# Softmax numerators written to SBUF, five convolution taps moved, and one weight product moved behind the layer-norm sum, in a fused three-block fp32 kernel

## The chip, the cores and the metric

The kernel runs on one core of one Trainium2 chip. The metric is device time in microseconds, the median of several executions. All operands are fp32. One launch computes three model blocks in a row for one sequence of 256 tokens.

## What is computed

The first block is a state-space mixer, then latent attention with 16 heads ("MLA"). The second block has sparse attention with 8 heads in 2 groups ("NSA") beside a causal convolution of 31 taps with a layer norm; both are gated and added. A gated feed-forward layer and a small gated addition follow. Cut to the parts that the change touches:

```python
# MLA, for each of 16 heads
s = q @ k.T * scale                      # 256 x 256, causal
p = softmax(s); o = p @ v
# NSA, for each head j of 4 and group g of 2: two attentions, "selected" and "window",
# which for 256 tokens are both causal over all keys
p = softmax(q @ k.T); o += gate * (p @ v)
# beside it
c = causal_dwconv(c, conv_w, conv_b)     # 31 taps, 512 channels
c = silu(layernorm(c, g, b))             # mean over the 512 channels
y_b = c @ w_conv_out + b_conv_out
ga, gb = sigmoid(zm)                     # 16 "merge gates" of 128 channels
```

## The kernel before, in words

Activations lie feature-major: 128 channels on the partitions, 256 tokens along the free axis. Every weight is streamed once from HBM in slabs of eight 128x128 blocks (SyncE issues the loads). ScalarE copies a slab to `wh` (L1032) and GpSimd subtracts to get the rest `wl` (L528, 128x1024, two SBUF inputs and an SBUF output). Each block of a projection (`project`, L547) is then three matmuls (L576 to L578), accumulated over the blocks; the result goes to one of three PSUM banks and is fetched by VectorE or ScalarE.

The order of the work is written out by hand for each engine, and semaphores join the engines. An engine runs its own list strictly in order; a wait at its head holds everything behind it.

MLA loop: for head `hd` TensorE runs the projections of head `hd+2`, transposes the probabilities of head `hd+1` (`prob_transpose`), computes the scores of `hd+2` (`scores`) and the values of `hd`. VectorE takes the row maximum (`mla_max`), ScalarE the exponential (`prob`, L1200), which writes over the scores in PSUM and sums the rows, and VectorE divides (`prob_scale`, L1753: a reciprocal, then two `tensor_scalar` of 128 and 256 columns from PSUM to `pn` in SBUF).

NSA loop: 16 units `x`, with the same steps: `unit_scores`, `nsa_max`, `nprob` (L1319), `nprob_scale` (L1928), `unit_transpose`, `nprob_evac`, `unit_accumulate`. `nprob_scale` writes its reciprocal into spare columns of the PSUM bank, multiplies it by the gates into `nrr`, and scales two pieces into `npn`. In between stand the merge gates (`project("mgN")`, 24 matmuls each), the convolution's output products `ybN`, and the 8 gates' evacuations.

The convolution's 128 steps (`conv31`; 31 taps and one bias for each of four channel tiles) run on VectorE between other work and are all issued before `cmp_centre(0)`. `conv_mean` (L887) waits for all of them, then sums `ccv` over the channels on TensorE with eight matmuls; `conv_centre` on VectorE subtracts the mean; ScalarE squares.

Around the entry of the NSA loop (L956 to L964) TensorE's list is: scores of the compressed attention, scores of unit 0, gate `mg2`, scores of unit 1, gate `mg3`, `cmp_transpose(0)` (waits for VectorE's `cmp_weights(0)`), `conv_mean`, `unit_transpose(0)`, and the loop. In the text below the last two gates before the loop are called by their places in `GATES_BEFORE`: gate 6 (`mg2`) and gate 7 (`mg3`).

Of the kernel before, what the change touches and what calls it, by code (L numbers as in the profile page):

```python
# [18 lines left out]
P = 128  # L19
T = 256  # L20
TB = T // P
# [225 lines left out]
def build(nc, slabs_dram, vec_dram, const_dram, x_dram, p_dram, out_dram):  # L247
# [5 lines left out]
    with ctx:  # L253
# [163 lines left out]
        def sem(name):  # L417
            if name not in sems:
                sems[name] = ctx.enter_context(nc.semaphore(name))
            return sems[name]  # L420

        def wait(eng, name, value):

            if value > 0:
                eng.wait_ge(sem(name), value)
# [118 lines left out]
        def _(pe):  # L544
            seen = [0]

            def project(name, hi, lo, ready=None):  # L547

                project_part(name, hi, lo, 0, jobs[name].kt, ready)
# [233 lines left out]

            def scores(hd):
                wait(pe, "act_evac", freed[jobs[f"qn{hd}"].out][1])
                wait(pe, "prob_norm", hd - 1)
                o = PS_S[hd % 2]
                e, i = hd % 2, hd // 2
                if hd == 0:
                    wait(pe, "decayed", SSM_H)  # L790
                    wait(pe, "rope_out", 9)
                for b in range(TB):
                    cols = slice(0, P) if b == 0 else slice(P, 3 * P)
                    q_, nk = slice(b * P, (b + 1) * P), (b + 1) * P
                    nc.tensor.matmul(o[:, cols], qn[:, hd % 2, q_], kn[:, hd % 2, 0:nk], start=b == 0, stop=False,  # L795
                                     skip_group_check=True)
                    nc.tensor.matmul(o[:, cols], qr[:, i, q_], kr[:, e, 0:nk], start=False, stop=False,  # L797
                                     skip_group_check=True)
                    d = o[:, 0:P] if b == 0 else o[:, 2 * P:3 * P]
                    ins = nc.tensor.matmul(d, ident_b[:], mask_s[:], start=False, stop=True, skip_group_check=True)  # L800
                ins.then_inc(sem("score"), 1)
# [85 lines left out]
            def conv_mean():  # L887

                pe.wait_ge(sem("conv_tap"), CONV_CT * (CONV_TAPS + 1))
                for k in range(CONV_CT):  # L890
                    ins = nc.tensor.matmul(conv_avg, ones[:], ccv[:, k, :], start=k == 0, stop=k == CONV_CT - 1)
                ins.then_inc(sem("ln_sum"), 1)
# [10 lines left out]

            def unit_scores(x):
                j, g, ty = x // 4, x // 2 % 2, x % 2
                wait(pe, "nprob_norm", x - 1)
                if x == 0:
                    for n in ("nq3", "ks", "kw"):
                        wait(pe, "dve_evac", freed[jobs[n].out][1])
                    wait(pe, "masks", 2)  # L910
                if x == 0:
                    wait(pe, "prob_norm", MLA_H)
                o, key = PS_S[x % 2], (ksT, kwT)[ty]
                for b in range(TB):
                    cols = slice(0, P) if b == 0 else slice(P, 3 * P)
                    nc.tensor.matmul(o[:, cols], nq[:, j, b * P:(b + 1) * P], key[:, g, 0:(b + 1) * P],  # L916
                                     start=b == 0, stop=False, skip_group_check=True)
                    d = o[:, 0:P] if b == 0 else o[:, 2 * P:3 * P]
                    ins = nc.tensor.matmul(d, ident_b[:], mask_n[:], start=False, stop=True, skip_group_check=True)
                ins.then_inc(sem("nscore"), 1)  # L920

            def unit_transpose(x):
                j, g, ty = x // 4, x // 2 % 2, x % 2
                wait(pe, "nprob_norm", x + 1)
                wait(pe, "nprob_tr_read", x)
                if x == 0:
                    wait(pe, "vc_read", 1)
                for c in range(3):
                    ins = nc.tensor.transpose(PS_TR[:, c * P:(c + 1) * P], npn[:, x % 2, c * P:(c + 1) * P], ident)
                ins.then_inc(sem("nprob_tr"), 1)  # L930
# [26 lines left out]
            unit_scores(0)  # L957
            project(f"mg{GATES_BEFORE[6]}", u, u_lo)
            unit_scores(1)
            project(f"mg{GATES_BEFORE[7]}", u, u_lo)  # L960
            cmp_transpose(0)
            conv_mean()
            unit_transpose(0)
            for x in range(NSA_UNITS):  # L964
                j = x // 4
# [45 lines left out]
        def _(act):  # L1011
# [187 lines left out]

            def prob(hd):  # L1200
                act.wait_ge(sem("max"), hd + 1)
                o, s = PS_S[hd % 2], (MLA_D + MLA_R) ** -0.5
                for b, c in enumerate((slice(0, P), slice(P, 3 * P))):
                    ins = nc.scalar.activation(o[:, c], o[:, c], ACT.Exp, bias=nm[:, hd % 2, b:b + 1], scale=s,
                                               accum_out=rs[:, hd % 2, b:b + 1])
                ins.then_inc(sem("prob"), 1)

# [110 lines left out]

            def nprob(x):  # L1319
                act.wait_ge(sem("nmax"), x + 1)  # L1320
                o = PS_S[x % 2]
                for b, c in enumerate((slice(0, P), slice(P, 3 * P))):
                    ins = nc.scalar.activation(o[:, c], o[:, c], ACT.Exp, bias=nnm[:, x % 2, b:b + 1],
                                               scale=-1.0, accum_out=nrs[:, x % 2, b:b + 1])
                ins.then_inc(sem("nprob"), 1)

# [87 lines left out]
        def _(dve):  # L1414
# [338 lines left out]
            def prob_scale(hd):  # L1753

                dve.wait_ge(sem("prob"), hd + 1)
                link(nc.vector.reciprocal(rr[:, hd % 2, :], rs[:, hd % 2, :]))
                wait(dve, "prob_tr", hd - 1)
                ts(pn[:, hd % 2, 0:P], PS_S[hd % 2][:, 0:P], rr[:, hd % 2, 0:1], None, ALU.mult)
                ts(pn[:, hd % 2, P:3 * P], PS_S[hd % 2][:, P:3 * P], rr[:, hd % 2, 1:2], None, ALU.mult)\
                    .then_inc(sem("prob_norm"), 1)  # L1760

            mla_max(0)
# [117 lines left out]
            for n in GATES_BEFORE[1:3]:  # L1880
                take_gate(n)
                conv31(6)
            conv31(21)
            take_gate(GATES_BEFORE[3])
            dve.wait_ge(sem("cmp_hid_hi"), 1)
            tt(hgl[:], PS_TR[:, 0:2 * P].rearrange("p (n c) -> p n c", n=2), hgh[:].bitcast(f32), ALU.subtract)\
# [41 lines left out]
            def nprob_scale(x):  # L1928

                j, g, ty = x // 4, x // 2 % 2, x % 2  # L1930
                dve.wait_ge(sem("nprob"), x + 1)
                bank = PS_S[x % 2]
                inverse = bank[:, 3 * P:3 * P + TB]
                link(nc.vector.reciprocal(inverse, nrs[:, x % 2, :]))
                col = (1 + ty) * 8 + g * NSA_J + j
                link(tt(nrr[:, x % 2, :], inverse, gates[:, :, col], ALU.mult))
                wait(dve, "nprob_tr", x - 1)
                ts(npn[:, x % 2, 0:P], bank[:, 0:P], nrr[:, x % 2, 0:1], None, ALU.mult)
                ts(npn[:, x % 2, P:3 * P], bank[:, P:3 * P], nrr[:, x % 2, 1:2], None, ALU.mult)\
                    .then_inc(sem("nprob_norm"), 1)  # L1940

            def cmp_centre(j):
# [19 lines left out]
            take_gate(GATES_BEFORE[6])  # L1962
            cmp_weights(0)
            nprob_scale(0)
            nsa_max(1)
            take_gate(GATES_BEFORE[7])
            nprob_scale(1)
            conv_centre()
            for x in range(NSA_UNITS):
                j = x // 4  # L1970
                if x + 2 < 16:
                    nsa_max(x + 2)
                if x % 4 == 0 and j:
                    cmp_weights(j)
                if x == 2:
                    conv_silu()
                if x + 2 < NSA_UNITS:
                    nprob_scale(x + 2)
                if x in CONV_BETWEEN:
                    n = CONV_BETWEEN[x]  # L1980
                    o = output(f"yb{n}")

                    wait(dve, "merge_gate", len(GATES_BEFORE) + sum(u < x for u in GATES_BETWEEN))
                    stt(mt[:, n, :], o[:, 0:T], v("b_co", n), gm[:, 8 + n, :], ALU.add, ALU.mult).then_inc(sem("dve_evac"), 1)
                if x in GATES_BETWEEN:
                    take_gate(GATES_BETWEEN[x])
                if x == 0:
                    inverse_root(n_ln)
                elif x == 1:
                    norm_tiles(n_ln)  # L1990
                    conv_bias()
                elif x == 2:
                    conv_low()
                if x % 4 == 3:
                    if j + 1 < NSA_J:
                        cmp_centre(j + 1)
                    dve.wait_ge(sem("natt_hi"), j + 1)
                    tt(onl[:, j, :], PS_Y[:, 0:T], onh[:, j, :].bitcast(f32), ALU.subtract).then_inc(sem("natt_lo"), 1)
# [199 lines left out]
```

## Time and profile before

| | us |
|---|---|
| median of 3 executions | 897.84 |
| the three | 896.16, 897.84, 897.91 |
| the profiled execution, its time | 896.16 |
| the profiled execution, its span | 894.4 |
| TensorE busy | 865.7 (97%) |
| GpSimd busy | 624.8 (70%) |
| VectorE busy | 540.4 (60%) |
| ScalarE busy | 484.6 (54%) |

Times in the rows are microseconds from the start of the span. In a timeline a line can stand for several like instructions in a row (x4); the last field in brackets is the idle time of the engine just before, and who ended it. Matmuls overlap in the pipeline, so their distance from start to start is what they cost.

### The profile page before, as it was taken

Reading aid. Unit: us, or ns where it says so; the run is one execution under the profiler, and the core shown is the slowest. Engines: PE = TensorE matmul, PEld = TensorE weight load, DVE = VectorE, ACT = ScalarE, POOL = GpSimd, SP = SyncE. Lnnn points to the kernel's source line nnn. Section 1 sums busy time; section 2 is a strip of 40 time slices with the busy share of each in tenths; the row PEclk is TensorE's granted clock in tenths of the full one; section 3 lists DMA queues with packets and bytes.
Section 4 is the critical chain, followed back from the end, with each engine's and each line's share of the span. In section 5 each row is a group of like instructions: output and inputs, shape, how many; then the busy total and the mean of one; then the engine's idle time right before and its main releaser. Section 6 shows DMA issues by size and latency. Waiting matters only on the chain.

```text
span 894.4 us, 18249 instructions
## 1 busy us (share of the span) xinstructions
PE 865.7 (97%) x7027; PEld 831.6 (93%) x7027; DVE 540.4 (60%) x1553; ACT 484.6 (54%) x919; POOL 624.8 (70%) x280
## 2 busy tenths in 40 slices
PE   7999999999999899999999999999999999999995
PEld 7999988889998799999999989888999999999995
DVE  5998757773244444445358998765556666641165
ACT  6655475654456455566545467765554444554351
POOL 3899756655987355556959798353776888889680
PEclk8999999999999999999999999999999999999997
DMA  8677632332775234343746567332555656567611
GB/s 324 176 215 223 196 112 84 93 92 75 224 208 158 91 119 121 110 127 119 215 137 193 170 202 214 95 101 90 148 174 169 189 185 189 184 190 219 184 48 48
DMA packets 38534, 138.85 MB, mean 155 GB/s; under 512 B 4272, under 2 KB 4272, under 8 KB 38448
## 3 DMA queue, kind: packets, MB, share of 16 engines
q1 hardware_dynamic: 38448, 137.69, 50.6%
q8 instruction: 56, 0.92, 0.4%
q14 instruction: 30, 0.25, 0.1%
HBM read 136.63 MB, written 1.05 MB: 154 GB/s over the span
## 4 chain that ended last, share of the span: by engine, by line
PE 75%; DVE 5%; POOL 4%; ACT 2%; issue 2%; DVEq 0%; ACTq 0%
PE ps L576 20%; PE ps L577 20%; PE ps L578 20%; POOL wl L528 4%; PE ps L916 1%; PE ps L795 1%; PE ps L621 1%; PE ps L797 1%; PE ps L940 1%; PE ps L603 1%; PE ps L817 1%; ACT wh L1032 1%; PE ps L770 1%; PE ps L809 1%; PE ps L703 1%
## 5 line engine op out<-in xcount | busy, mean ns | idle before, releaser
L528 POOL TENSOR_TENSOR wl<-raw,wh 128x1024 fp32r<-128x1024 f32 x254 | 609.1, 2423 | 228.8 <-ACT wh L1032 228.4
L576 PE MATMUL ps<-uh,wh 128*128 128x256 f32 x1248 | 353.7, 283 | 7.2 <-DVE ul L1524 3.7
L577 PE MATMUL ps<-ul,wh 128*128 128x256 f32 x1248 | 349.5, 280 | 0.0
L578 PE MATMUL ps<-uh,wl 128*128 128x256 f32 x1248 | 349.0, 280 | 0.0
L1032 ACT ACTIVATE wh<-raw 128x1024 fp32r<-128x1024 f32 x256 | 265.0, 1055 | 90.2 <-PE ps L578 86.7
L576 PEld LDWEIGHTS ps<-uh,wh 128*128 128x128 f32 x1248 | 235.6, 189 | 12.1 <-DVE ul L1524 3.9
L577 PEld LDWEIGHTS ps<-ul,wh 128*128 128x128 f32 x1248 | 235.6, 189 | 0.0
L578 PEld LDWEIGHTS ps<-uh,wl 128*128 128x128 f32 x1248 | 235.2, 188 | 0.0
L1682 DVE TENSOR_TENSOR h<-ps,h 128x256 f32<-128x256 f32 x32 | 13.6, 425 | 110.1 <-PE ps L578 109.9
L577 PE MATMUL ps<-ffl,wh 128*128 128x256 f32 x176 | 49.3, 280 | 0.0
L576 PE MATMUL ps<-ffh,wh 128*128 128x256 f32 x176 | 49.1, 279 | 0.0
L578 PE MATMUL ps<-ffh,wl 128*128 128x256 f32 x176 | 49.1, 279 | 0.0
L1589 DVE SCALAR_TENSOR_TENSOR ps<-cpad,vec,ps 128x256 f32<-128x256 f32 x120 | 48.7, 481 | 0.1
L1488 DVE TENSOR_TENSOR fraw<-ps,late 128x256 f32<-128x256 f32 x44 | 18.4, 421 | 38.8 <-PE ps L578 38.7
L1589 DVE SCALAR_TENSOR_TENSOR ps<-sraw,vec,ps 128x256 f32<-128x256 f32 x96 | 38.9, 475 | 0.0
L1589 DVE SCALAR_TENSOR_TENSOR ps<-fraw,vec,ps 128x256 f32<-128x256 f32 x88 | 38.1, 480 | 0.0
L576 PE MATMUL ps<-ogh,wh 128*128 128x256 f32 x128 | 36.1, 282 | 0.0
L576 PE MATMUL ps<-ynh,wh 128*128 128x256 f32 x128 | 36.1, 282 | 0.0
L577 PE MATMUL ps<-ogl,wh 128*128 128x256 f32 x128 | 35.8, 280 | 0.0
L578 PE MATMUL ps<-ynh,wl 128*128 128x256 f32 x128 | 35.8, 280 | 0.0
L578 PE MATMUL ps<-ogh,wl 128*128 128x256 f32 x128 | 35.7, 279 | 0.0
L577 PE MATMUL ps<-ynl,wh 128*128 128x256 f32 x128 | 35.7, 279 | 0.0
(362 smaller groups left out, 1754.9 us busy)
## 6 DMA issues: line engine op xcount, KB each, us to landing
raw<-slabs SPq DMA_DIRECT2D x256, 512.0 KB, 3.9
h<-x_fm SPq DMA_DIRECT2D x4, 256.0 KB, 6.2
out_fm<-outb SPq DMA_DIRECT2D x4, 256.0 KB, 2.2
cst<-shape_consts SPq DMA_DIRECT2D x1, 768.0 KB, 8.6
vec<-vectors SPq DMA_DIRECT2D x1, 303.5 KB, 4.2
pin<-p_fm SPq DMA_DIRECT2D x1, 256.0 KB, 4.2
```

The source lines that it names most:

```text
L528: nc.gpsimd.tensor_tensor(wl[:, s % PART_RING, :], raw[:, s % RAW_RING, :], wh[:, s % PART_RING, :].bitcast(f32), ALU.subtract).then_inc(s ...
L576: nc.tensor.matmul(res, w_h, a_h, start=first, stop=False)
L577: nc.tensor.matmul(res, w_h, a_l, start=False, stop=False)
L578: ins = nc.tensor.matmul(res, w_l, a_h, start=False, stop=last)
L603: ins = nc.tensor.matmul(PS_M[:, n.col + c:n.col + c + 1], src[:, b * P:(b + 1) * P], ones[:, 0:1], start=n.summed or k == g * per, stop=n ...
L621: ins = nc.tensor.matmul(n.rstd[:, b * P:(b + 1) * P], n.root[:, b:b + 1].broadcast_to([P, P]), ident, start=True, stop=True)
L703: nc.tensor.matmul(o[:, 0:T], xdt[:, j % 2, 0, e, :], m[:, 0:T], start=True, stop=False)
L770: nc.tensor.matmul(PS_TR[:, 0:T], swap, rx[:, i % 2, :], start=True, stop=True)\
L1032: nc.scalar.activation(wh[:, s % PART_RING, :], raw[:, s % RAW_RING, :], ACT.Copy)\
L1488: tt(dst, o[0:rows, 0:T], late[0:rows, :], ALU.mult).then_inc(sem("dve_evac"), 1)
L1589: return stt(dst, src, w, dst, ALU.mult, ALU.add)
L1682: tt(h[:, k, :], o[:, 0:T], h[:, k, :], ALU.add).then_inc(sem("dve_evac"), 1)
```

## The change

Four things are done. (1) The exponentials of both attentions write to `pn` and `npn` in SBUF in place of the scores in PSUM; the scaling works in place there; the reciprocal of NSA is kept in `nrr` in SBUF. ScalarE takes over VectorE's wait for the transposes of two units before. (2) `scores` and `unit_scores` wait for the exponential of two units before (`prob`, `nprob`) instead of for its scaling. (3) Five of the 128 convolution steps are issued later on VectorE: after `nprob_scale(0)`. (4) On TensorE gate 7 stands behind `cmp_transpose(0)` and `conv_mean` instead of ahead of them, and its fetch on VectorE behind `conv_centre`.

```diff
 def scores(hd):                                   # TensorE
-    wait(pe, "prob_norm", hd - 1)
+    wait(pe, "prob", hd - 1)
 def unit_scores(x):
-    wait(pe, "nprob_norm", x - 1)
+    wait(pe, "nprob", x - 1)
     if x == 0:
-        wait(pe, "prob_norm", MLA_H)
+        wait(pe, "prob", MLA_H)
...
 unit_scores(1)
-project(f"mg{GATES_BEFORE[7]}", u, u_lo)
 cmp_transpose(0)
 conv_mean()
+project(f"mg{GATES_BEFORE[7]}", u, u_lo)
 unit_transpose(0)
...
 def prob(hd):                                     # ScalarE
     act.wait_ge(sem("max"), hd + 1)
+    wait(act, "prob_tr", hd - 1)
-        ins = nc.scalar.activation(o[:, c], o[:, c], ACT.Exp, ...
+        ins = nc.scalar.activation(pn[:, hd % 2, c], o[:, c], ACT.Exp, ...
 def nprob(x):
     act.wait_ge(sem("nmax"), x + 1)
+    wait(act, "nprob_tr", x - 1)
-        ins = nc.scalar.activation(o[:, c], o[:, c], ACT.Exp, ...
+        ins = nc.scalar.activation(npn[:, x % 2, c], o[:, c], ACT.Exp, ...
...
 def prob_scale(hd):                               # VectorE
-    wait(dve, "prob_tr", hd - 1)
-    ts(pn[:, hd % 2, 0:P], PS_S[hd % 2][:, 0:P], rr[:, hd % 2, 0:1], None, ALU.mult)
-    ts(pn[:, hd % 2, P:3 * P], PS_S[hd % 2][:, P:3 * P], rr[:, hd % 2, 1:2], None, ALU.mult)\
+    ts(pn[:, hd % 2, 0:P], pn[:, hd % 2, 0:P], rr[:, hd % 2, 0:1], None, ALU.mult)
+    ts(pn[:, hd % 2, P:3 * P], pn[:, hd % 2, P:3 * P], rr[:, hd % 2, 1:2], None, ALU.mult)\
         .then_inc(sem("prob_norm"), 1)
...
-conv31(21)
+conv31(16)
 take_gate(GATES_BEFORE[3])
...
 def nprob_scale(x):
-    bank = PS_S[x % 2]
-    inverse = bank[:, 3 * P:3 * P + TB]
-    link(nc.vector.reciprocal(inverse, nrs[:, x % 2, :]))
+    link(nc.vector.reciprocal(nrr[:, x % 2, :], nrs[:, x % 2, :]))
-    link(tt(nrr[:, x % 2, :], inverse, gates[:, :, col], ALU.mult))
-    wait(dve, "nprob_tr", x - 1)
-    ts(npn[:, x % 2, 0:P], bank[:, 0:P], nrr[:, x % 2, 0:1], None, ALU.mult)
-    ts(npn[:, x % 2, P:3 * P], bank[:, P:3 * P], nrr[:, x % 2, 1:2], None, ALU.mult)\
+    link(tt(nrr[:, x % 2, :], nrr[:, x % 2, :], gates[:, :, col], ALU.mult))
+    ts(npn[:, x % 2, 0:P], npn[:, x % 2, 0:P], nrr[:, x % 2, 0:1], None, ALU.mult)
+    ts(npn[:, x % 2, P:3 * P], npn[:, x % 2, P:3 * P], nrr[:, x % 2, 1:2], None, ALU.mult)\
         .then_inc(sem("nprob_norm"), 1)
...
 cmp_weights(0)
 nprob_scale(0)
+conv31(len(taps))
 nsa_max(1)
-take_gate(GATES_BEFORE[7])
 nprob_scale(1)
 conv_centre()
+take_gate(GATES_BEFORE[7])
```

## Rows read from the trace of the kernel before

**Rows 1.** What TensorE waited for: releaser, us in total, times, longest
```profile
PE ps L576 <- DVE ul L1524: 3.7, 1, 3.7
...
PE ps L809 <- DVE pn L1759: 1.5, 1, 1.5
```

**Rows 2.** Windows: us, busy of PE, PEld, DVE, ACT, POOL, clock, DMA, GB/s
```profile
312.00:405.00 93.00, 93.00 (x735) 89.64 (x734) 42.73 (x129) 53.89 (x139) 50.40 (x22) 1.00 0.40 120
556.00:630.00 74.00, 74.00 (x549) 63.84 (x548) 46.52 (x163) 45.21 (x126) 33.15 (x14) 1.00 0.33 99
9.00:12.00 3.00, 3.00 (x15) 3.00 (x16) 2.47 (x7) 3.00 (x8) 0.00 (x0) 0.50 1.02 423
```

**Rows 3.** TensorE's timeline at the entry of the NSA loop
```profile
551.22 0.36 PE L576 MATMUL ps<-uh,wh 128*128 128x256 f32 x1
...
554.13 0.27 PE L947 MATMUL ps<-cst,cpn 128*128 128x128 f32 x1
...
555.97 0.49 PE L929 MATMUL ps<-cst,npn 128*128 128x128 f32 x3
```

**Rows 4.** VectorE's timeline there: two convolution steps, then the softmax work
```profile
548.22 0.87 DVE L1807 TENSOR_SCALAR ccv<-ps,vec 128x256 f32<-128x256 f32 x2
...
552.41 0.29 DVE L1958 TENSOR_TENSOR cpn<-cpn,ps 128x128 f32<-128x128 f32 x1
...
552.82 0.16 DVE L1936 TENSOR_TENSOR nrr<-ps,gates 128x2 f32<-128x2 f32 x1
```

**Rows 5.** Groups by line and form: count, busy us, mean ns, idle before
```profile
L1759 DVE TENSOR_SCALAR pn<-ps,rr 128x256 f32<-128x256 f32 x16 | 7.6, 476 | 0.0
```

**Rows 6.** A line with all tensors in SBUF: duration ns min/median/max, starts
```profile
L1904 DVE TENSOR_SCALAR sq<-sq,vec x4: 340/341/559, 569.6 to 570.6; 128x256 f32<-128x256 f32 x4
```

**Rows 7.** Timeline of such instructions beside GpSimd's subtractions
```profile
22.33 2.40 DVE L1550 TENSOR_SCALAR sp<-sp,vec 32x256 f32<-32x256 f32 x1
15.14 9.45 POOL L528 TENSOR_TENSOR wl<-raw,wh 128x1024 fp32r<-128x1024 f32 x4 [14.70 <-ACT wh L1032]
17.27 0.31 DVE L1543 TENSOR_TENSOR gain<-vec 128x8 f32<-128x8 f32 x1
490.79 6.50 DVE L1854 TENSOR_TENSOR cx<-ce,vec 128x120 f32<-128x120 f32 x8
490.95 4.83 POOL L528 TENSOR_TENSOR wl<-raw,wh 128x1024 fp32r<-128x1024 f32 x2 [0.41 <-ACT wh L1032]
```

**Rows 8.** GpSimd's timeline: loop entry, around units 6, 7 and 10
```profile
544.85 9.45 POOL L528 TENSOR_TENSOR wl<-raw,wh 128x1024 fp32r<-128x1024 f32 x4
...
585.35 2.40 POOL L528 TENSOR_TENSOR wl<-raw,wh 128x1024 fp32r<-128x1024 f32 x1 [3.31 <-ACT wh L1032]
588.17 4.70 POOL L528 TENSOR_TENSOR wl<-raw,wh 128x1024 fp32r<-128x1024 f32 x2 [0.42 <-ACT wh L1032]
599.77 4.71 POOL L528 TENSOR_TENSOR wl<-raw,wh 128x1024 fp32r<-128x1024 f32 x2 [6.90 <-ACT wh L1032]
```

**Rows 9.** VectorE's timeline in units 6, 7 and 10
```profile
585.17 0.35 DVE L1938 TENSOR_SCALAR npn<-ps,nrr 128x128 f32<-128x128 f32 x1
589.13 0.16 DVE L1936 TENSOR_TENSOR nrr<-ps,gates 128x2 f32<-128x2 f32 x1
601.33 0.16 DVE L1936 TENSOR_TENSOR nrr<-ps,gates 128x2 f32<-128x2 f32 x1
```

**Rows 10.** TensorE's timeline: the transposes of units 6, 7 and 10
```profile
586.81 0.49 PE L929 MATMUL ps<-cst,npn 128*128 128x128 f32 x3
590.42 0.38 PE L929 MATMUL ps<-cst,npn 128*128 128x128 f32 x2
603.68 0.49 PE L929 MATMUL ps<-cst,npn 128*128 128x128 f32 x3
```

**Rows 11.** MLA loop, one of 14 like heads: scaling, and GpSimd's next
```profile
345.63 0.35 DVE L1758 TENSOR_SCALAR pn<-ps,rr 128x128 f32<-128x128 f32 x1
346.73 4.73 POOL L528 TENSOR_TENSOR wl<-raw,wh 128x1024 fp32r<-128x1024 f32 x2 [2.38 <-ACT wh L1032]
```

More of the change, by code:

```diff
@@ L1201, in prob @@
                 act.wait_ge(sem("max"), hd + 1)
+                wait(act, "prob_tr", hd - 1)
                 o, s = PS_S[hd % 2], (MLA_D + MLA_R) ** -0.5
                 for b, c in enumerate((slice(0, P), slice(P, 3 * P))):
-                    ins = nc.scalar.activation(o[:, c], o[:, c], ACT.Exp, bias=nm[:, hd % 2, b:b + 1], scale=s,
+                    ins = nc.scalar.activation(pn[:, hd % 2, c], o[:, c], ACT.Exp, bias=nm[:, hd % 2, b:b + 1], scale=s,
                                                accum_out=rs[:, hd % 2, b:b + 1])
@@ L1320, in nprob @@
                 act.wait_ge(sem("nmax"), x + 1)
+                wait(act, "nprob_tr", x - 1)
                 o = PS_S[x % 2]
                 for b, c in enumerate((slice(0, P), slice(P, 3 * P))):
-                    ins = nc.scalar.activation(o[:, c], o[:, c], ACT.Exp, bias=nnm[:, x % 2, b:b + 1],
+                    ins = nc.scalar.activation(npn[:, x % 2, c], o[:, c], ACT.Exp, bias=nnm[:, x % 2, b:b + 1],
                                                scale=-1.0, accum_out=nrs[:, x % 2, b:b + 1])
```

## Prediction

> **What bounds the kernel now.** I read the waits of TensorE first, because it is busy for 97% of the span. There the reader is to see how short the list is: the longest single wait is 3.7 us at the start, and of the softmax work only one shows, 1.5 us for the first MLA head's `pn` [rows 1]. Then the windows: in 93.00 us of the MLA loop and 74.00 us of the NSA loop TensorE is busy for all of them at a granted clock of 1.00 [rows 2]. So in both loops nothing that VectorE or ScalarE does ends last. Time can be won there only by taking work from TensorE, which this change doesn't do, and any wait that it puts on TensorE is added in full, as nothing later waits for another engine long enough to take it back. Last I read the timelines around the moved pieces, for when each input is ready and when TensorE asks for it.
>
> **Waits that change their semaphore: 0.** `scores(hd+2)` now waits for the exponential of `hd`, not for its scaling. But TensorE's list has `prob_transpose(hd+1)` ahead of it, which waits for the scaling of `hd+1`, a later event than either; in the NSA loop `unit_transpose(x)` stands ahead of `unit_scores(x+2)` in the same way. The wait is met before and after. ScalarE's new wait for the transposes of two units before is met too: the row maximum that it waits for needs scores that TensorE issues behind those transposes. If it were not, the slab copies behind it on ScalarE would be late, then GpSimd, then TensorE.
>
> **The scaling in SBUF: shorter, but no longer alone.** The 256-column scaling from PSUM takes 476 ns [rows 5], one with source and result in SBUF 341 ns at the median [rows 6]. I take 0.13 us off, and half, 0.07, off the 128-column one: 0.20 us a head or unit. Of 32 such gains TensorE sees one, at the first MLA head, where it waits [rows 1]: -0.2 us. An exponential that writes to SBUF I cost at 0; hidden in the loops, it could show only at that first head.
>
> The same kind of instruction has another price. One of the four in [rows 6] took 559 ns: it was issued while GpSimd subtracted. One of 32x256 took 2.40 us, and ended at 24.73, when GpSimd's run of four (15.14 + 9.45 = 24.59) was over [rows 7]. A product of only 8 columns with both inputs in SBUF took 0.31 us beside that run; its first subtraction ends at about 17.50 and the product at 17.58. And eight products that would take 0.35 us or less each took 6.50 us beside two subtractions of 2.4 us [rows 7]: the two engines took turns, one product, one subtraction, and again. So an instruction of VectorE with everything in SBUF (a `tensor_scalar`, or two SBUF inputs) waits for the subtraction that runs, and a waiting subtraction goes ahead of the next one. Bounds for one such instruction: 0.13 us less than now, 2.4 us more. The old scaling (PSUM source) and the old `nrr` product (reciprocal in PSUM) had no such partner. So the question is where they meet.
>
> The Trainium skill ("SBUF — State Buffer", Who interferes with whom) says that the pair of ports which both engines use is locked for a whole instruction by whichever issues first, and it names a two-input SBUF instruction and the fast form of `tensor_scalar` as users of it. By that rule unit 6 below, where GpSimd asks 0.02 us ahead, would be lost and cost 1.3 us more than I put into the sum.
>
> In the MLA loop they don't meet: the scaling starts at 345.63 and would be done by 346.2, and GpSimd starts at 346.73 [rows 11]; all 14 heads of the loop repeat this, since ScalarE makes GpSimd's next input only after the exponential. Cost 0.
>
> **The loop entry, where most of it is.** Now gate 7 runs from 551.22 to 554.13 [rows 3], and its 2.91 us cover VectorE's softmax of the compressed attention. After the change nothing stands between the scores of unit 1 and `cmp_transpose(0)`, which waits for a weight product that ends at 552.41 + 0.29 = 552.70 [rows 4]. TensorE is free at about 551.2: a wait of 1.5 us. The transpose takes 0.1, and then `conv_mean` waits for all 128 steps, the last five of which VectorE now does behind `nprob_scale(0)`. There the `nrr` product would start at 552.82 [rows 4], while GpSimd's run of four lasts until 544.85 + 9.45 = 554.30 [rows 8]. Held until then, it ends at 554.45; the two scalings start at 554.5 and 554.7, the five steps at 554.95. Two bias steps take 0.87 us and one about 0.48 [rows 4, 5], so a step adds 0.39, and five take 4 x 0.39 + 0.48 = 2.04: done at 557.0. TensorE was free at 552.9: a wait of 4.1 us. Together 5.6 us. As a check: mean and transpose take 555.97 - 554.13 = 1.84 us now [rows 3]; 557.0 + 1.7 for the mean alone + 2.9 for gate 7 = 561.6 for the transposes of unit 0, against 555.97. Without the meeting of the product and GpSimd the five steps would end at 555.5 and the sum of waits be 4.1; that is the low end.
>
> The five steps bring nothing where they leave: VectorE's next pieces wait for TensorE's gates, and the counts of steps between the later gate fetches stay the same. Nor does anything behind `conv_mean` suffer more: gate 7 and gate 4 now cover the centring, the squares and the fetches. Of what is moved, gate 7's fetch and its tanh come behind `conv_centre`, but nothing reads that gate before the merge.
>
> **The clock.** A wait of 3.7 us at the start [rows 1] was followed by a stretch at granted clock 0.50, the lower level of 1.2 GHz: 15 matmuls in 3.00 us [rows 2], where gate 7's 24 take 2.91 [rows 3]. Two waits of 5.6 us with one transpose between them look like that start. If some 5 us of work run at 0.50, they cost 5 x (1 - 0.121 / 0.200) = 2.0 us. Bounds 0 and 2.4; I take 2.0, as the idle time is longer than the one that I can see did it.
>
> **Meetings inside the NSA loop.** Unit 7: the product at 589.13 [rows 9] falls into GpSimd's pair of subtractions from 588.17, the first of which ends at 590.52 [rows 8]. The product then passes, the second subtraction takes its turn until about 593.0, and the scalings end at about 593.6. TensorE asks at 590.42 [rows 10]: 3.2 us. Unit 10: product at 601.33, the pair from 599.77 ends at 604.5 [rows 8], the scalings at 605.1, TensorE asks at 603.68: 1.5 us. Unit 6: the first scaling starts at 585.17, the second would at 585.37, and GpSimd is ready at 585.35 [rows 8, 9]: a tie. Lost, it costs until 588.1 against 586.81 [rows 10], 1.3 us; I leave it at 0. The other units either miss GpSimd or have more than 2 us to spare. If the two engines didn't take turns, unit 7 would cost 0.7 and unit 10 nothing.
>
> **Sum.** 5.6 + 2.0 + 3.2 + 1.5 - 0.2 = 12.1 us. The profiled execution took 896.16 (span 894.4 and 1.76 around it), the fastest of the three; the sum on it is 908.3. The median lies 1.7 higher; I add half of that and predict 909.0.
>
> **Rivals.** (B) Only the order counts: the in-place instructions meet nothing that matters, because the short product or the pointer form doesn't wait, or because the phases slip. For it: overlaps of 0.1 us decide in places. Against it: [rows 7]. Waits of 4.1 - 0.2: 900.1, or 900.9 with the same half; with the clock's 2.0, 902.9. Chance 0.2. (C) More meetings: unit 6 loses its tie (+1.3), which pushes unit 7's product into the next subtraction as well (+1), and a wait of some 4 us there lowers the clock a second time (+2): 913.3. Chance 0.12. (D) It gets faster, because the softmax chains (maximum, exponential, scaling, transpose) bind both loops after all: 32 x 0.20 = 6.4 off, 4.1 on, 894.7. It decides from the point where the chains' gain passes the entry's 4.1, at 21 of 32 heads and units. Against it stand the 93.00 of 93.00 and 74.00 of 74.00 in [rows 2]; chance 0.04. (E) The new order isn't felt, as the waits at the entry close elsewhere: within 0.2% of 897.8 (about what a measurement of this kernel can tell from no change), 0.04. The forecast has 0.6.
>
> **Numbers.** The range goes from B's lower case, 900.5, to 914. Faster by over 0.2%: 0.04; within: 0.04; slower: 0.92.
>
> **What would show it.** In the profile after: TensorE's waits have a new line of some 1.5 us at L947 for `cpn` and one of about 4 us at `conv_mean` for `ccv`; right behind it a window at clock 0.50; the in-place scalings at 0.27 and 0.34 us, but a few of them, or of the `nrr` products, at 1 to 2.5 us, each ending with a subtraction of GpSimd; a wait at the transposes of units 7 and 10; the MLA loop's 93.00 us unchanged. The forecast is wrong if the wait at `conv_mean` is under 2 us, if no small product takes over 0.2 us, or if the MLA loop gets shorter.

## The result and the profile after

| | before | after |
|---|---|---|
| median, us | 897.5 (4 runs) | 912.35 (4 runs) |
| lowest to highest | 896.16 to 897.91 | 911.56 to 913.31 |
| profiled execution: time, span | 896.16, 894.4 | 910.75, 909.0 |

The profiled execution of after is not among the four. The changed kernel is slower: 1.0163 times the time before, 95% interval 1.0150 to 1.0175, which is 14.9 us. The two profiled spans differ by 14.6 us, so the traces hold nearly the whole of it.

The head of the page of after. The instruction counts are those of before:

```profile
span 909.0 us, 18249 instructions
PE 871.5 (96%) x7027; PEld 835.2 (92%) x7027; DVE 544.1 (60%) x1553; ACT 484.8 (53%) x919; POOL 624.6 (69%) x280
PEclk9999999999999999999999998999999999999997
```

TensorE is busy 5.8 us longer with the same 7027 matmuls, and the row of its clock has an 8 in the slice from 545 to 568 us. The rest is idle time. What TensorE of after waited for (releaser, us in total, times, longest):

```profile
...
PE ps L929 <- DVE npn L1937: 4.2, 2, 3.4
PE ps L891 <- DVE ccv L1808: 3.7, 1, 3.7
...
PE ps L576 <- DVE ul L1526: 2.7, 1, 2.7
PE ps L947 <- DVE cpn L1956: 1.3, 1, 1.3
PE ps L809 <- DVE pn L1760: 1.3, 1, 1.3
```

Against [rows 1], the first, second and fourth line are new; the third is the wait at the start, 3.7 before; the last is the wait of the first MLA head, down from 1.5. The entry of the NSA loop as TensorE of after has it (start, us, work; in brackets the idle time before), to be read against [rows 3]:

```profile
552.10 0.22 PE L919 MATMUL ps<-mask_n,ident_b 128*128 128x128 bf16 x1
553.65 0.33 PE L947 MATMUL ps<-cst,cpn 128*128 128x128 f32 x1 [1.33 <-DVE cpn L1956]
557.72 3.78 PE L891 MATMUL ps<-ccv,ones 128*128 128x256 f32 x8 [3.74 <-DVE ccv L1808]
560.94 0.70 PE L576 MATMUL ps<-uh,wh 128*128 128x256 f32 x1
...
564.18 0.49 PE L929 MATMUL ps<-cst,npn 128*128 128x128 f32 x3
...
602.32 0.89 PE L929 MATMUL ps<-cst,npn 128*128 128x128 f32 x3 [3.44 <-DVE npn L1937]
...
618.13 0.55 PE L929 MATMUL ps<-cst,npn 128*128 128x128 f32 x3 [0.76 <-DVE npn L1937]
```

VectorE of after at the same place, and then in units 6 and 7:

```profile
553.31 0.29 DVE L1956 TENSOR_TENSOR cpn<-cpn,ps 128x128 f32<-128x128 f32 x1
553.51 0.16 DVE L1933 RECIPROCAL nrr<-nrs 128x2 f32<-128x2 f32 x1
553.70 1.42 DVE L1935 TENSOR_TENSOR nrr<-nrr,gates 128x2 f32<-128x2 f32 x1
...
556.79 0.87 DVE L1808 TENSOR_SCALAR ccv<-ps,vec 128x256 f32<-128x256 f32 x2
...
592.49 2.51 DVE L1937 TENSOR_SCALAR npn<-npn,nrr 128x256 f32<-128x256 f32 x1
...
598.20 1.44 DVE L1935 TENSOR_TENSOR nrr<-nrr,gates 128x2 f32<-128x2 f32 x1
599.68 2.33 DVE L1936 TENSOR_SCALAR npn<-npn,nrr 128x128 f32<-128x128 f32 x1
601.92 0.34 DVE L1937 TENSOR_SCALAR npn<-npn,nrr 128x256 f32<-128x256 f32 x1
```

GpSimd of after, around the entry, then in units 6, 7 and 10:

```profile
541.00 14.10 POOL L528 TENSOR_TENSOR wl<-raw,wh 128x1024 fp32r<-128x1024 f32 x6
...
592.47 2.37 POOL L528 TENSOR_TENSOR wl<-raw,wh 128x1024 fp32r<-128x1024 f32 x1 [3.13 <-ACT wh L1032]
597.25 4.67 POOL L528 TENSOR_TENSOR wl<-raw,wh 128x1024 fp32r<-128x1024 f32 x2 [2.40 <-ACT wh L1032]
612.99 2.36 POOL L528 TENSOR_TENSOR wl<-raw,wh 128x1024 fp32r<-128x1024 f32 x1 [11.07 <-ACT wh L1032]
615.53 2.40 POOL L528 TENSOR_TENSOR wl<-raw,wh 128x1024 fp32r<-128x1024 f32 x1 [0.18 <-ACT wh L1032]
```

Read the last two fences together. The product of two columns, 0.16 us of work, starts at 553.70 and ends at 555.12; GpSimd's run ends at 541.00 + 14.10 = 555.10. In unit 7 the product ends at 599.64, where the second subtraction of the pair has just started (599.58); the scaling behind it then takes 2.33 us and ends at 602.01, when the pair has ended at 601.92. One instruction of VectorE passes at each end of a subtraction.

Windows of after, in the columns of [rows 2]: the MLA loop, the stretch from `conv_mean` to the end of gate 7, and the stretch behind unit 7's wait.

```profile
312.00:405.00 93.00, 93.00 (x735) 89.65 (x734) 40.22 (x129) 53.88 (x142) 50.21 (x22) 1.00 0.40 118
557.60:564.20 6.60, 6.48 (x33) 5.76 (x34) 3.12 (x9) 2.97 (x9) 2.38 (x1) 0.71 0.18 50
602.20:605.60 3.40, 3.28 (x11) 2.17 (x12) 2.26 (x9) 1.29 (x5) 0.00 (x0) 0.52 0.51 192
```

The MLA loop: VectorE's work fell from 42.73 to 40.22 us, TensorE's 93.00 us stayed. Behind both waits the granted clock is down. Over the 6.60 us it is 0.71 on average: 0.50, the lower level, from 557.6 to 561.0, and 0.94 from 561.0 to 564.2. Over the 3.40 us behind unit 7 it is 0.52.

The starts of the transposes of each unit in the two traces give the sum step by step:

| transposes of | before, us | after, us | later by | new at this step |
|---|---|---|---|---|
| first MLA head | 308.1 | 309.0 | 0.9 | 0.9: differences over the first 300 us, less 0.2 at this head |
| unit 0 | 555.97 | 564.18 | 8.2 | 7.3: the entry |
| unit 5 | 583.08 | 591.18 | 8.1 | -0.1 |
| unit 6 | 586.81 | 595.05 | 8.2 | 0.1 |
| unit 7 | 590.42 | 602.32 | 11.9 | 3.7: the wait at `npn` |
| unit 8 | 595.89 | 609.42 | 13.5 | 1.6: the low clock behind it |
| unit 10 | 603.68 | 618.13 | 14.5 | 0.9 |
| unit 15 | 624.61 | 639.22 | 14.6 | 0.2 |

### The profile page after: what moved, and what is told of

It reads as the page before. It is cut to its first block, busy times and chain, and to the rows that moved or that the text cites. A ratio compares the mean times of both kernels' runs of the same rounds, so it can differ in the third digit from the quotient of the medians.

```text
span 909.0 us, 18249 instructions
## 1 busy us (share of the span) xinstructions
PE 871.5 (96%) x7027; PEld 835.2 (92%) x7027; DVE 544.1 (60%) x1553; ACT 484.8 (53%) x919; POOL 624.6 (69%) x280
## 4 chain that ended last, share of the span: by engine, by line
PE 70%; DVE 7%; POOL 4%; ACT 3%; issue 3%; DVEq 0%; ACTq 0%
PE ps L576 20%; PE ps L577 19%; PE ps L578 19%; POOL wl L528 4%; PE ps L795 1%; PE ps L621 1%; PE ps L797 1%; PE ps L603 1%; PE ps L817 1%; ACT wh L1032 1%; PE ps L916 1%; PE ps L940 1%; DVE npn L1937 1%; PE ps L770 1%; PE ps L809 1%
## 5 line engine op out<-in xcount | busy, mean ns | idle before, releaser
L1684 DVE TENSOR_TENSOR h<-ps,h 128x256 f32<-128x256 f32 x32 | 13.6, 424 | 110.2 <-PE ps L578 109.9
```

What stands on the lines that cost most here:

```text
L1684: tt(h[:, k, :], o[:, 0:T], h[:, k, :], ALU.add).then_inc(sem("dve_evac"), 1)
```

## The experiments

Each was run beside the kernel before on the same chip; "over" means over that kernel's median there (897.4, 897.9 and 897.6 us in the three groups). A diff is against after unless it says otherwise.

### The two halves apart

`e1_sbuf_only`: the SBUF form with the old order.

```diff
-cmp_transpose(0); conv_mean(); project(f"mg{GATES_BEFORE[7]}", u, u_lo)
+project(f"mg{GATES_BEFORE[7]}", u, u_lo); cmp_transpose(0); conv_mean()
-conv31(16)
+conv31(21)
-conv31(len(taps))                 # behind nprob_scale(0); take_gate(7) back too
```

> The changed kernel with the order of before: gate 7 ahead of cmp_transpose(0), all 128 convolution steps ahead of cmp_centre(0). Exponentials and scalings in SBUF stay. Theory (turns with GpSimd): the entry of the NSA loop costs nothing (the product is still held to about the end of GpSimd's run, but gate 7 covers it); unit 7 costs 3.2 to 3.7 us and a low clock behind it 0 to 1.6, unit 10 0.8 to 1.5, the first MLA head gives 0.2 back: 4 to 6.5 us over the kernel before, about 902.5. Rival (only the order counts): 0, about 897.3.

Measured 905.34 us, 1.0092 [1.0075, 1.0109], 8.0 over, which is more than expected. Three waits at the transposes instead of two; unit 6 is the third:

```profile
PE ps L929 <- DVE npn L1937: 5.7, 3, 3.4
```

GpSimd and VectorE of this kernel in unit 6; GpSimd starts 0.01 us ahead:

```profile
587.63 2.36 POOL L528 TENSOR_TENSOR wl<-raw,wh 128x1024 fp32r<-128x1024 f32 x1 [3.09 <-ACT wh L1032]
587.64 2.49 DVE L1937 TENSOR_SCALAR npn<-npn,nrr 128x256 f32<-128x256 f32 x1
```

Unit 6 cost 1.7 us here (from the starts, as in the table), unit 7 3.7, the clock behind it 1.6, unit 10 0.9. So the SBUF form alone costs 8 us and gives back 0.2.

`e2_order_only`: the kernel before with the tap move and gate 7's move alone.

> The kernel before with the new order alone: gate 7 behind conv_mean, five steps behind nprob_scale(0); exponentials in PSUM, scaling from PSUM, reciprocal in PSUM. Theory: waits of 1.5 us and, as nothing holds the product, 2.7 to 2.9 us at conv_mean; the clock may fall (0 to 2.0): 4.2 to 6.2 us over the kernel before, about 902. No small product over 0.2 us, no wait at units 7 and 10. Rival (the order costs nothing once the loop has filled): under 1 us. With the run before this one, the sum of the two should be near the whole change, 14.9 us, if the two parts don't interact by more than the 1.3 us at the entry and the clock.

Measured 903.45 us, 1.0071 [1.0056, 1.0086], 6.1 over. No wait in the units. TensorE at the entry:

```profile
553.77 0.33 PE L947 MATMUL ps<-cst,cpn 128*128 128x128 f32 x1 [1.43 <-DVE cpn L1958]
556.78 3.35 PE L891 MATMUL ps<-ccv,ones 128*128 128x256 f32 x8 [2.68 <-DVE ccv L1807]
```

And the window behind the waits, in the columns of [rows 2]:

```profile
556.80:563.00 6.20, 6.20 (x32) 5.56 (x33) 3.19 (x8) 3.13 (x10) 2.38 (x1) 0.72 0.29 86
```

The waits are 4.1 us and the clock fell here too, which together account for the 6.1. With 8.0 of the other half that is 14.1, against 14.9 together. Two interactions between the halves show below, one of +1.2 us at the entry (the held product delays the late taps) and one of -1.6 at unit 6.

The traces allow a closer comparison, if the start of the kernel, which differs from execution to execution, is left out. Counted from the transposes of the first MLA head to those of unit 15:

| kernel | first MLA head | unit 15 | longer than before by |
|---|---|---|---|
| before | 308.06 | 624.61 | |
| after | 309.00 | 639.22 | 13.7 |
| `e1_sbuf_only` | 309.65 | 634.27 | 8.1 |
| `e2_order_only` | 309.19 | 631.63 | 5.9 |
| `e4_taps_back` | 307.35 | 632.74 | 8.8 |
| `e7b_busy_entry` | 309.69 | 638.26 | 12.0 |
| `e8b_busy_both` | 309.36 | 636.53 | 10.6 |

By these the sum closes: 8.1 + 5.9 + 1.2 - 1.6 = 13.6, against 13.7.

### Which piece of the order

`e3_gate_back`: after, with gate 7 (and its fetch) back in front of `cmp_transpose(0)`, the five taps still late.

```diff
-cmp_transpose(0); conv_mean(); project(f"mg{GATES_BEFORE[7]}", u, u_lo)
+project(f"mg{GATES_BEFORE[7]}", u, u_lo); cmp_transpose(0); conv_mean()
```

> The changed kernel with gate 7 (projection and fetch) back ahead of cmp_transpose(0) and conv_mean; the five steps stay late. Theory: no wait at cmp_transpose(0); conv_mean still waits for the steps, 557.0 - 554.2 = 2.8 us, perhaps 0.4 more as the fetch of gate 7 is not ahead of them; the clock stays at its upper level there, as the idle time is one piece under 3 us. About 14.9 - 1.5 - 1.8 - 1.0 = 10.6 over before, 908. If the late steps were harmless behind the gate: about 902.5, as without the new order.

Measured 907.94 us, 1.0123 [1.0108, 1.0138], 10.6 over, as expected. Of the entry one wait is left, and `conv_mean`'s eight matmuls take the usual time behind it:

```profile
557.30 2.00 PE L891 MATMUL ps<-ccv,ones 128*128 128x256 f32 x8 [2.42 <-DVE ccv L1808]
```

`e4_taps_back`: after, with the five taps back in their old place, gate 7 still late.

```diff
-conv31(16)
+conv31(21)
...
-conv31(len(taps))
```

> The changed kernel with all 128 steps ahead of cmp_centre(0) again; gate 7 stays behind conv_mean. Theory: conv_mean no longer waits; the wait of 1.3 to 1.5 us at cmp_transpose(0) stays and gate 7 is no cover for anything else that TensorE asks for; clock at its upper level at the entry. So 1.5 over the kernel with SBUF alone: about 904. Rival (the place of the gate is what costs): over 907.

Measured 905.18 us, 1.0091 [1.0076, 1.0106]: 0.2 under `e1_sbuf_only`, where 1.5 over it had been expected. The intervals of the two are some 1.5 us wide to either side; by the table of traces above it is 0.7 over. The wait of 1.5 is there, and `conv_mean` follows at the usual pace, but other places changed too:

```profile
552.10 0.33 PE L947 MATMUL ps<-cst,cpn 128*128 128x128 f32 x1 [1.43 <-DVE cpn L1956]
552.26 1.89 PE L891 MATMUL ps<-ccv,ones 128*128 128x256 f32 x8
```

Its waits at the transposes:

```profile
PE ps L929 <- DVE npn L1937: 4.2, 2, 3.4
```

Two of them, not three: unit 6 costs 0.1 us. Its long scaling is as long as in `e1_sbuf_only` (2.50 us), but VectorE reaches it about 1.5 us earlier against TensorE (it starts at 585.24, and TensorE asks at about 587.7; in `e1_sbuf_only` 587.64 and 588.7), and so it ends when TensorE asks. With gate 7 late, VectorE gains this lead; with gate 7 early (`e1_sbuf_only` and `e3_gate_back`) unit 6 costs 1.7 and about 0.9 us. That gate 7's place makes the difference is shown by the four runs. The lead is there before unit 6: at the convolution's last piece on VectorE (L1917) it waits 0.41 us for ScalarE in `e4_taps_back` and in after, while in `e1_sbuf_only` and `e3_gate_back` it comes to that piece with hardly a pause (under 0.1 us). By which of the pieces ahead of it the lead arises isn't settled.

The low clock behind unit 7 cost more here, though the wait is the same (3.45 us). The transposes of unit 8 follow those of unit 7 by 603.04 - 595.07 = 7.97 us, against 7.10 in after and 5.47 in before: 2.5 us, and not 1.6. The granted clock was 0.76 already within the wait (592.0 to 595.0) and 0.50 from 595.0 to 599.0, where in after it was still 1.00 from 599.0 to 602.2. With 1.5 at the entry, -1.6 at unit 6 and +0.9 here the trace adds up to 0.8.

### Which small instruction meets GpSimd

`e5_small_psum`: after, with the reciprocal back in PSUM, so that the product has one SBUF input.

```diff
-link(nc.vector.reciprocal(nrr[:, x % 2, :], nrs[:, x % 2, :]))
+inverse = PS_S[x % 2][:, 3 * P:3 * P + TB]
+link(nc.vector.reciprocal(inverse, nrs[:, x % 2, :]))
-link(tt(nrr[:, x % 2, :], nrr[:, x % 2, :], gates[:, :, col], ALU.mult))
+link(tt(nrr[:, x % 2, :], inverse, gates[:, :, col], ALU.mult))
```

> The changed kernel with the reciprocal of NSA back in the spare PSUM columns, so that neither the reciprocal nor the small product has all operands in SBUF; the two scalings stay in place. Theory (turns): it hardly helps, since the two scalings are two instructions for two subtractions: at the entry the first scaling is held in the product's place (0.2 us less), at unit 7 the first scaling is held by one subtraction and the second by the next, done at the same time as before. About 911.5 to 912.5. Rival (the small product is what loses the turns, as it is the first and adds a third instruction): unit 7's wait falls from 3.4 to about 1.2 us and its low clock goes: about 908.

Measured 910.90 us, 1.0142 [1.0124, 1.0160], a little under the range expected. VectorE in unit 7, beside GpSimd's pair from 596.02 to 600.70:

```profile
596.99 0.16 DVE L1936 TENSOR_TENSOR nrr<-ps,gates 128x2 f32<-128x2 f32 x1
597.18 1.30 DVE L1937 TENSOR_SCALAR npn<-npn,nrr 128x128 f32<-128x128 f32 x1
598.41 2.44 DVE L1938 TENSOR_SCALAR npn<-npn,nrr 128x256 f32<-128x256 f32 x1
```

The product no longer waits. The first scaling takes its place and is held to the end of the first subtraction, the second scaling to the end of the second: the same 3.3 us for TensorE. At the entry the first scaling is held (1.31 us) in place of the product. Unit 10 costs nothing here, against 0.9 in after: with one instruction fewer to be held, the second scaling (0.34 us at 613.95) gets through in the gap of 0.17 us between the two subtractions.

`e6_product_only`: `e2_order_only` with just the reciprocal and the product in SBUF; the scalings read PSUM.

```diff
-link(nc.vector.reciprocal(inverse, nrs[:, x % 2, :]))
-link(tt(nrr[:, x % 2, :], inverse, gates[:, :, col], ALU.mult))
+link(nc.vector.reciprocal(nrr[:, x % 2, :], nrs[:, x % 2, :]))
+link(tt(nrr[:, x % 2, :], nrr[:, x % 2, :], gates[:, :, col], ALU.mult))
```

> The kernel before with the new order, and of the SBUF forms only the reciprocal and the small product (nrr <- nrr, gates, 128x2); exponentials in PSUM and scaling from PSUM. Theory: a product of two columns is held as long as one of 256: 1.4 us at the entry and at unit 7, but it is the only one to be held, so each meeting costs one subtraction at most: wait at conv_mean 3.8 to 4.0 us, at unit 7 1.2 to 1.6 us in place of 3.4, no fall of the clock there, unit 10 nothing. 897.4 + 1.5 + 3.9 + 1.8 + 1.4 = 906.0. If small products were not held: 903.5, as with the order alone.

Measured 906.09 us, 1.0094 [1.0079, 1.0109], 8.2 over, near the expected total, but not by the expected parts. In unit 7:

```profile
597.01 1.43 DVE L1935 TENSOR_TENSOR nrr<-nrr,gates 128x2 f32<-128x2 f32 x1
598.48 0.35 DVE L1937 TENSOR_SCALAR npn<-ps,nrr 128x128 f32<-128x128 f32 x1
598.74 0.48 DVE L1938 TENSOR_SCALAR npn<-ps,nrr 128x256 f32<-128x256 f32 x1
```

The product was held for one subtraction, and the scalings from PSUM ran at full speed beside the next one: done at 599.2, when TensorE asked (its transposes start at 599.27). One held instruction costs unit 7 next to nothing (0.1 us, where 1.4 had been expected); it takes two, one for each subtraction. At the entry the held product lengthens `conv_mean`'s wait from 2.7 to 3.9, and the low clock behind it cost 1.9 us instead of 1.7 (from `conv_mean` to the transposes of unit 0 it is 6.57 us here and 6.32 in `e2_order_only`, against 1.73 + 2.91 before). That the expected total came out is in part luck.

### The clock

`e7_busy_entry` and `e8_busy_both`: after, with matmuls that nobody reads put into TensorE's waits, at the entry alone and also in unit 7's.

```diff
+def keep_busy(n):
+    for _ in range(n):
+        nc.tensor.matmul(PS_TR[:, 3 * P:4 * P], ones[:], ones[:], start=True, stop=True)
+pe.wait_ge(sem("vc_read"), 1); keep_busy(11)
 cmp_transpose(0)
+keep_busy(32)
 conv_mean()
...
+if x == 6:                                       # e8_busy_both alone
+    pe.wait_ge(sem("nprob_tr_read"), 7); keep_busy(28)
 unit_transpose(x + 1)
```

> The changed kernel with idle-time fillers on TensorE: 11 matmuls of 128x128 ones ahead of cmp_transpose(0) and 32 ahead of conv_mean, into PSUM columns that nothing reads. They should take about 1.2 and 3.5 us, less than the waits of 1.5 and 3.9. Theory (the clock is a price of its own): granted clock 1.00 over the entry, conv_mean's eight matmuls 1.9 us instead of 3.8, so 1.5 to 1.9 us faster than the changed kernel: about 910.6; the fall behind unit 7 stays. Rival (conv_mean and gate 7 are slow for another reason, such as late weights): 912.3 or more.

> As the run before, and 28 such matmuls more ahead of the transposes of unit 7 (about 3.1 us, where the wait was 3.4). Theory: the second fall of the clock goes as well, another 1.5 us: about 909.1. If the filler turns out longer than the wait, the surplus is added.

Measured 914.46 and 914.70 us (1.0185 and 1.0187). Both missed: each `keep_busy` call turned out to be two matmul passes in fp32 (43 calls, 86 matmuls in the trace), so the filler was twice as long as the waits and became work on the path. They were repeated with about half as many.

`e7b_busy_entry` (5 and 15 calls) and `e8b_busy_both` (5, 15 and 13):

> The changed kernel with shorter fillers than in the two runs before: 5 matmuls of 128x128 ones ahead of cmp_transpose(0) and 15 ahead of conv_mean, which at the 0.22 us each of those runs take 1.1 and 3.4 us, less than the waits of 1.3 and 3.7. Theory (the clock is a price of its own): granted clock 1.00 over the entry, conv_mean and gate 7 at full pace, 1.8 us faster than the changed kernel: about 910.5; the fall behind unit 7 stays. Rival (they are slow for another reason): 912.3 or more.

> As the run before, and 13 such matmuls (2.9 us) ahead of the transposes of unit 7, where the wait was 3.4 us. Theory: no fall of the clock between start and end, another 1.6 us: about 908.9.

Measured 909.45 us (1.0134 [1.0120, 1.0148]) and 908.02 us (1.0116 [1.0102, 1.0130]). TensorE of the first at the entry (L958 is the filler):

```profile
554.57 0.33 PE L947 MATMUL ps<-cst,cpn 128*128 128x128 f32 x1 [0.16 <-DVE cpn L1963]
554.74 3.51 PE L958 MATMUL ps<-ones 128*128 128x128 f32 x30
558.49 1.99 PE L891 MATMUL ps<-ccv,ones 128*128 128x256 f32 x8 [0.24 <-DVE ccv L1815]
```

Its windows there and behind unit 7:

```profile
558.00:564.00 6.00, 5.76 (x42) 5.35 (x41) 3.82 (x11) 3.51 (x11) 2.40 (x1) 1.00 0.16 63
600.00:606.00 6.00, 4.62 (x20) 3.54 (x21) 4.14 (x12) 1.76 (x8) 0.97 (x1) 0.72 0.48 170
```

`conv_mean` takes 1.99 us in place of 3.78, and the kernel is 2.9 us faster than after by the medians, 1.7 by the table of traces, though TensorE gets `ccv` no earlier. Filling unit 7's wait as well takes off another 1.4; there the window over units 6 and 7 of the second kernel shows a clock of 1.00:

```profile
596.00:606.00 10.00, 9.44 (x76) 8.60 (x75) 7.10 (x15) 4.47 (x16) 4.69 (x2) 1.00 0.40 129
```

So both falls of the clock follow from the waits. The medians give 4.3 us for them together (912.35 - 908.02); the table of traces, which leaves the start out, gives 13.7 - 10.6 = 3.1, nearer to the 1.8 + 1.6 read from the trace of after.

### Taking the meeting away

`e9_feed_later`: `e1_sbuf_only` with ScalarE's slab copies for `ybN`, which release GpSimd, behind the exponential of the unit.

```diff
-if x in CONV_BETWEEN:
-    feed(f"yb{CONV_BETWEEN[x]}")
 if x == 2:
     conv_tanh()
 if x + 2 < 16:
     nprob(x + 2)
+if x in CONV_BETWEEN:
+    feed(f"yb{CONV_BETWEEN[x]}")
```

> The kernel with SBUF alone (order of before), and ScalarE's slab copies for the convolution's output products put behind the exponential of the same step instead of ahead of it, so that GpSimd starts about 1.1 us after the exponential's end, when the three small instructions of VectorE are done. Theory (the price is the meeting, not the form of the instruction): the waits at units 7 and 10 go, with the low clock behind unit 7; the one at unit 6 (1.7 us) stays, as its slab copy already stands behind the exponential: 899 to 900. Rival: the meeting only moves to the next unit, 903 or more.

Measured 899.97 us, 1.0030 [1.0019, 1.0041]: 5.4 us below `e1_sbuf_only` with not one instruction more or less. VectorE in unit 7, and GpSimd's next subtraction:

```profile
592.45 0.16 DVE L1935 TENSOR_TENSOR nrr<-nrr,gates 128x2 f32<-128x2 f32 x1
592.65 0.29 DVE L1936 TENSOR_SCALAR npn<-npn,nrr 128x128 f32<-128x128 f32 x1
592.85 0.35 DVE L1937 TENSOR_SCALAR npn<-npn,nrr 128x256 f32<-128x256 f32 x1
...
593.24 2.37 POOL L528 TENSOR_TENSOR wl<-raw,wh 128x1024 fp32r<-128x1024 f32 x1 [3.21 <-ACT wh L1032]
```

The exponential comes first, VectorE scales, and only then does GpSimd get its input, as it always was in the MLA loop [rows 11]. Unit 6, whose meeting is with another subtraction, keeps its wait of 1.5, the larger part of the 2.3 us that are left. Not every meeting went: unit 10's second scaling now meets another subtraction (2.52 us, from 604.89), which costs 0.3 us in place of 0.9.

### A version that is no slower than before

`e11_cover`: the kernel before, with the SBUF form in the MLA loop alone, where the engines never meet (its 16 in-place scalings of 256 columns took 0.35 us each), and the first head's transposes behind a projection that doesn't need them.

```diff
-prob_transpose(0)
 for hd in range(MLA_H - 2):
     head_proj(hd + 2)
+    if hd == 0:
+        prob_transpose(0)
```

> The kernel before with two things: MLA alone in the SBUF form (scaling in place), NSA untouched; and prob_transpose(0), where TensorE waits 1.5 us, put behind the projections of head 2 (15 matmuls, 1.8 us) instead of ahead of them. Theory (a wait goes when work that is ready stands ahead of it; MLA meets no subtraction): the 1.5 us go, no new wait, so 1.3 to 1.5 us faster than the kernel before: about 896.2, ratio 0.9984. The in-place form gives nothing more, since its 0.2 us fell into that wait. Rival: the wait comes back at prob_transpose(1) or at the values of head 0, since VectorE and ScalarE are still one chain behind: within 0.3 us of before.

Measured 896.25 us over 11 runs against 897.62 over 17 of before, 0.9987 [0.9978, 0.9996]. The wait of [rows 1] at L809 is gone:

```profile
309.97 0.49 PE L809 MATMUL ps<-cst,pn 128*128 128x128 f32 x3
```

It is 1.4 us, the size of the wait, and 0.13%: less than the 0.2% that a few runs could tell, but with this many the interval is below one. The diff shows the move alone; the SBUF form was in the same run, and the two weren't measured apart.

## Right and wrong, step by step

| step | predicted, us | measured, us | by |
|---|---|---|---|
| changed semaphores | 0 | 0 | no wait of TensorE at the scores, none of ScalarE for the transposes |
| first MLA head | -0.2 | -0.2 | 1.5 to 1.3 |
| entry: `cmp_transpose` and `conv_mean` | 1.5 + 4.1 | 5.4 | 7.3 less the clock's part; the idle fields say 1.33 and 3.74 |
| clock at the entry | 2.0 | 1.8 | `conv_mean` and gate 7, 560.94 - 557.72 and 564.18 - 560.94, against 1.73 and 2.91 |
| unit 6 | 0 | 0.1 | tie lost, but covered |
| unit 7 | 3.2 | 3.7 | wait 3.44 |
| clock behind unit 7 | 0 | 1.6 | unit 8 |
| unit 10 | 1.5 | 0.9 | wait 0.76 |
| first 300 us | 0 | 1.1 | before the changed part |

**The entry** went much as put. `cpn` ended 0.29 us behind 553.31; TensorE waited 1.3. The product was held until GpSimd's run ended, the scalings and the five steps followed, and `conv_mean` started late by what the two parts say: 2.7 us by the order (`e2_order_only`) and 1.2 by the product (`e6_product_only`). Both pieces of the order are needed for the full price. Putting gate 7 back takes away the first wait and, with it, the fall of the clock (`e3_gate_back`); putting the taps back takes away the second, larger wait (`e4_taps_back`).

**Rival B** (only the order counts) was put at 900.9 to 902.9. Its premise fell, as in-place instructions were held for up to 1.4 us (the product) and 2.5 us (the scalings); the order alone measured 903.45.

**The taking of turns** carried unit 7 and was right, in the form that two instructions of VectorE are each held for one subtraction. Which instructions these are doesn't matter in unit 7: the product and the first scaling in after, both scalings in `e5_small_psum`. With one of the kind, the unit costs 0.1 us (`e6_product_only`), and with the subtraction released later, 0.1 as well (`e9_feed_later`). The Trainium skill says that the shared pair of ports goes for a whole instruction to whichever issues first ("SBUF — State Buffer", Who interferes with whom). The trace agrees at unit 6: GpSimd's 592.47 is 0.02 us ahead of the scaling's 592.49, and the scaling took 2.51 us.

**Unit 6** is where I was right for no good reason. The tie that I left open was lost in after, `e1_sbuf_only`, `e4_taps_back` and `e9_feed_later` alike, in `e1_sbuf_only` for 1.7 us. That it cost 0.1 in after is due to VectorE's lead with gate 7 late, which my working of unit 6 didn't hold: I took the distances between the engines from the trace of before and shifted them as a block.

**The second fall of the clock** is the term that the sum lacked. I had it only in rival C, tied to a loss in unit 6 and a wait of some 4 us in unit 7, while unit 7's own wait of 3.2 us, which I had worked out, is nearly as long as the 3.7 us at the start [rows 1] that I used for the entry. The same evidence should have been applied to both waits. It is 1.6 us by the trace, and `e8b_busy_both` shows it filled. The Trainium skill ("TensorE: Matmul & The Clock Gate", HAM oscillation — how this bites in real kernels) describes a kernel in which a long wait for data between two pieces of work makes the next piece start at the lower clock, each time anew. The windows at 0.71 and 0.52 agree with it, though the waits here are for VectorE; not every wait did this (last section).

**Unit 10** was put too high: 1.5, and 0.9 measured. I kept GpSimd's pair back to back as in [rows 8]; in after the second of the pair came 0.18 us behind the first, the product (held 0.83 us) and the first scaling (0.29 us) both passed in between, and only the second scaling was held.

**The first 300 us** differ by 1.1 us between the two profiled executions, in code that the change leaves alone. I had allowed 0.85 for the distance between the profiled run and the median, and this is of that size. The transposes of the first head start between 307.35 and 309.82 in the traces of the kernels here that keep them in their old place, whatever was changed behind them.

With the second fall left out and unit 10 too high the errors partly cancel: 12.1 forecast for the profiled execution, 14.6 measured, of which 1.6 is the missing clock term and 1.1 the start. The median of 912.35 lies nearer to rival C's 913.3 than to the 909.0 of the forecast, but of C's three steps only the fall of the clock came near its price (2 put, 1.6 measured): the tie of unit 6 was lost for 0.1 us, and unit 7's product met the first subtraction of its pair, not the next.

Two slips of arithmetic stand in the working. Unit 10's 605.1 - 603.68 is 1.4 and not 1.5, and the lower end of the range, 900.5, is neither of rival B's figures, 900.1 and 900.9. The forecast moves by no more than 0.1.

## What to carry to other kernels

Before an operand is moved from PSUM to SBUF, look for GpSimd's work at that time: 0.2 us was saved in each unit, and three meetings in sixteen units, with the fall of the clock behind one, cost 8 us. Where both must share, release GpSimd behind the instruction that TensorE waits for; that reordering alone brought back 5.4 us. When a wait of a few us is added to a TensorE that was never idle, price the clock behind every such wait, and before moving a cover away from a chain name what TensorE has left to do while the chain runs.

## What the hardware showed that I had not expected

- An instruction of two columns was held as long as a large one: 1.42 us at the entry, 1.44 in unit 7, for 0.16 us of work. A reciprocal from SBUF to SBUF just ahead of it was not (0.16 us at 553.51, with GpSimd busy until 555.10).
- Waits of 1.4 and 2.7 us with one transpose between them were followed by a lower clock (0.72 over 6.2 us, `e2_order_only`), and so was one wait of 3.4 us (0.52 over 3.4 us, after). Single waits of 1.4 and 2.4 us were not: 1.00 from 552.0 to 554.0 in `e4_taps_back`, and 1.00 from 557.3 to 560.0 in `e3_gate_back`.
- The same wait before unit 7 (3.44 us in after, 3.45 in `e4_taps_back`) was followed by a loss of 1.6 us in one kernel and of 2.5 us in the other, so its price can't be read off its length alone.
